# Last feed-forward of a two-layer hybrid backbone: three of its four groups by seven block products, one modulation unit moved

## The chip, the cores and the metric

The kernel runs on one core of one Trainium2 chip. The metric is device time in microseconds (us) of one execution; of several executions the median counts. All sums below are in us unless they say ns.

## The reference, cut to what matters

Two layers work on 768 tokens of width 1024: 256 context tokens and 512 latent tokens. Each layer is a feed-forward, a mixer (attention and a matrix memory) and a second feed-forward. The change concerns the very last feed-forward. There the context is no longer wanted, so it runs on the 512 latent tokens alone, and its output `y` closes the program through a norm, a gate and a residual sum:

```python
def swiglu(h, wg, wu, wd):
    return (jax.nn.silu(h @ wg) * (h @ wu)) @ wd

mod_x = (jax.nn.silu(c) @ w_mod[l] + b_mod[l]).reshape(bsz, N_MOD, 1, d)
y = swiglu(sandwich_in(h, m, sub, p), p['w_gate'][j], p['w_up'][j], p['w_down'][j])
x = h + 0.5 * m[:, 3 * sub + 2] * rms_norm(y, p['norm_post'][sub])
```

`w_gate` and `w_up` are 1024 x 2752, `w_down` is 2752 x 1024. `mod_x` is a matrix-vector product with a weight of 1024 x 9216 for each layer. It is cut into 18 units of 512 columns, and a unit into eight pieces of 128 rows.

## The kernel before

**Precision.** A product of two float32 matrices is made of three TensorE matmuls: both operands are split into a high half and a low remainder, and high x high, high x low and low x high are added (`three`, L2275 to L2277). So every weight tile passes ScalarE (`wsp` high: L1060 for a whole tile, L1074 for half a tile) and then VectorE (`wsp` low: L1579, L1590) before TensorE may use it. There are four raw tiles in flight (`raw`) and two split tiles (`wsp`).

**Tiling of a feed-forward.** Hidden units stand in 22 chunks of 128, in four groups of 5, 5, 5 and 7 chunks (the first has two chunks as a head, two whole ones and a half one). A group is an up phase (gate and up products of its chunks, the activation into `aT`) and a down phase (eight steps, one for each 128 output columns, two token halves a step, added up in `yF` by VectorE: L1725 in the first group, L1728 after it). Tokens stand in two halves of 384 columns; in the last feed-forward, of 256.

**Two ways through an up phase.** `chunk` is the classical one: eight blocks of 128 rows, two weights, two token halves, three matmuls each, so 96 matmuls a chunk. `seven` is a Winograd form of Strassen's scheme: the 2 x 2 block product (gate and up against upper and lower rows, two token halves) takes seven products of half a tile, of 12 matmuls each, so 84 a chunk. For it GpSimd (POOL) forms sums. `sums_of_inputs` makes 40 sums of the normalised input, once for each feed-forward, right after the input is ready (L868). `sums_of_weights` makes four sums of 128 x 512 for each chunk (L909, L913, L916, L920). The sums of the input are split by ScalarE and VectorE (L1203, L1818), one in the half chunk and three in the first down phase; they overlay `xT`, `yF` and others, so `xT` goes to a DRAM tensor (`spill`) at the start and comes back in the last down phase. VectorE puts the seven products together: L1864, L1867, L1871, L1872, L1878, L1880 and L1887 read a product in PSUM and a sum in SBUF, L1849 and L1884 multiply gate and up, L1853 makes the low remainder of the activation. `classical_groups` says how many groups of a feed-forward go the classical way; `has_sevens` follows from it.

**Modulation units.** VectorE makes a unit by 16 multiply-adds of 128 x 512 (`mod_tiles`, L1619 and L1622); two buffers of 512 KB hold its weight quarters, which SyncE's DMA queue (SP) loads in its own order between weight tiles (L683). When the last piece is added, TensorE turns the unit (`mod_turn`, L2337, eight transposes) and VectorE reduces it (L1629). The table `MOD_AT` says in which step of which phase pieces are made.

**What sets the order.** Every engine runs a list that the code writes out in order. It waits on semaphores and never passes one. In `seven` the waits that matter here are these. The low half of operand m+4 follows product m, since split tiles hold four operands. The third product of a chunk waits until L1887 of the chunk before has emptied its PSUM bank. The four sums of the next chunk's weights wait for the fourth, sixth and seventh low half of this chunk and the second of the next.

Of the kernel before, what the change touches and what calls it, by code (L numbers as in the profile page):

```python
# [41 lines left out]
L = 2  # L42
# [24 lines left out]
GROUPS = [(0, 5), (4, 5), (9, 5), (14, 7)]  # L67
UP_TILES = [5, 10, 10, 14]
SLOTS, OWN_SLOTS = 7, 5
QUARTERS = 7  # L70
def classical_groups(l, j): return {(0, 0): 2, (L - 1, 1): len(GROUPS)}.get((l, j), 1)
def has_sevens(l, j): return classical_groups(l, j) < len(GROUPS)
RAW, CONV, MODR, MODR0 = 4, 2, 2, 6
HW = 384
# [99 lines left out]
def strassen_tile(t):  # L174

    for l in range(L):
        for j in range(2):
            for g in range(classical_groups(l, j), len(GROUPS)):
                t0 = up_tile0(l, j, g)
                if t0 <= t < t0 + UP_TILES[g]:  # L180
                    return t0, GROUPS[g][1]
    return None
# [83 lines left out]
def seven_before(l, j, g):  # L266

    n = 0
    for ll in range(L):
        for jj in range(2):  # L270
            for gg in range(classical_groups(ll, jj), len(GROUPS)):
                if (ll, jj, gg) < (l, j, g):
                    n += GROUPS[gg][1]
    return n
# [84 lines left out]
def norm_orders():  # L359
# [14 lines left out]
    for l in range(L):  # L374
        for sub in range(3):
            walk(lead_steps(l, sub, "ACT"), None if (l, sub) == (0, 0) else (l, sub - 1) if sub else (l - 1, 2),
                 (l, sub))
            for k in range(KD):
# [14 lines left out]
UP, DOWN = 0, 1  # L393
# [4 lines left out]
    (0, 1): {(0, UP): [2, 2, 2, 2, 0, 0], (0, DOWN): [0, 0, 0, 2, 2, 2, 2, 0], (1, UP): [2, 2, 2, 2, 2],  # L398
             (1, DOWN): [2, 2, 2, 2, 2, 2, 2, 0], (2, UP): [2, 2, 2, 2, 2], (2, DOWN): [2, 2, 2, 2, 2, 2, 2, 0],
             (3, UP): [2, 2, 2, 2, 0, 0, 0]},  # L400
    (1, 1): {(0, UP): [2, 2, 2, 2, 0, 0], (1, UP): [2, 2, 2, 2, 0, 0, 0, 0, 0, 0]},
}
MOD_AT[1, 0] = MOD_AT[0, 1]
def mod_pieces(l, j, g, phase, step):
# [2505 lines left out]
```

## Time and profile before

| | us |
|---|---|
| median of 3 executions | 2950.05 |
| lowest, highest | 2943.40, 2950.11 |
| the profiled execution | 2945.03 |
| its span, first to last instruction | 2943.40 |
| TensorE (PE) busy in the span | 2779.9 (94%) |
| VectorE (DVE) busy | 2028.8 (69%) |
| ScalarE (ACT) busy | 1096.2 (37%) |
| GpSimd (POOL) busy | 806.1 (27%) |
| mean granted TensorE clock | 0.977 of 2.4 GHz |

The profiled execution is 1.6 longer than its span. The last feed-forward takes the stretch from about 2530 to the end: its head and first up phase to 2598.4, the first down phase to 2628.6, the second up phase to 2686.3, the third from 2714.7 to 2771.5, the fourth from 2799.9 to 2879.4. In these stretches a row of the trace gives the start, the duration, the engine, the line, and the tile that is written and those that are read. Matmuls are pipelined: a 256-column matmul has a duration of 281 ns but the next one starts 118 ns after it. The last feed-forward but one (the first one of the second layer, about 1600 to 2150) runs groups 2 to 4 by `seven` on 384-column halves and is the nearest thing in the trace to what the change makes of the last one.

### The profile page before, as it was taken

To read this page: it belongs to the slowest core of one execution; us is meant where nothing else is said; L and a number is where in the kernel's file an instruction comes from. 1 tells how busy PE (TensorE), PEld (TensorE's weight loads), DVE (VectorE), ACT (ScalarE), POOL (GpSimd) and SP (SyncE) were. 2 spreads that over 40 slices of the span, in tenths; PEclk is the share of its full clock that TensorE was granted. 3 is DMA by queue.
4 is the path that set the end of the run, shared out by engine and by line. 5 is a ranking of instruction groups with operands and counts; after the bars stand their busy time and mean duration, and the time that the engine had idled before them with its cause. 6 is when DMAs were issued, how large, how long until landed. Compare 5 with 4: busy or idle time off the path is not lost.

```text
span 2943.4 us, 44693 instructions
## 1 busy us (share of the span) xinstructions
PE 2779.9 (94%) x17096; PEld 2653.5 (90%) x17096; DVE 2028.8 (69%) x3481; ACT 1096.2 (37%) x1888; POOL 806.1 (27%) x619
## 2 busy tenths in 40 slices
PE   6999999989999889999999899999989998899998
PEld 5999999988878889999999799999978877899997
DVE  5876889657346677989886779888656447664434
ACT  3312324453443352324245333324444534522233
POOL 3700313240043275312225811313240123400002
PEclk8999999999999899999999999999999999999999
DMA  7444443442221342443435433443542412443333
GB/s 235 141 136 127 138 129 94 138 152 58 86 54 33 105 150 66 133 127 93 144 86 151 139 104 106 131 130 87 149 134 58 131 34 86 116 140 97 88 98 110
DMA packets 468063, 332.24 MB, mean 113 GB/s; under 512 B 36118, under 2 KB 419452, under 8 KB 467340
## 3 DMA queue, kind: packets, MB, share of 16 engines
q1 hardware_dynamic: 459280, 304.65, 35.4%
q10 hardware_dynamic: 8572, 24.74, 2.3%
q8 instruction: 136, 2.23, 0.3%
q14 instruction: 75, 0.61, 0.1%
HBM read 312.11 MB, written 17.22 MB: 112 GB/s over the span
## 4 chain that ended last, share of the span: by engine, by line
PE 72%; DVE 12%; issue 5%; POOL 4%; ACT 4%; DMA 2%; SPq 0%; POOLq 0%; ACTq 0%; DVEq 0%
PE ps L2275 21%; PE ps L2276 21%; PE ps L2277 21%; POOL scr L841 3%; ACT wsp L1060 2%; DVE wsp L1579 2%; DVE macc L1622 2%; PE ps L2700 2%; PE ps L2675 1%; PE ps L2676 1%; DVE hn L1685 1%; POOL wsp L850 1%; PE ps L2337 1%; ACT hn L1111 1%; PE ps L2687 1%
## 5 line engine op out<-in xcount | busy, mean ns | idle before, releaser
L2275 PE MATMUL ps<-hn,wsp 128*128 128x384 f32 (+1 forms) x2400 | 785.3, 327 | 44.0 <-DVE hn L1685 22.6
L2276 PE MATMUL ps<-hn,wsp 128*128 128x384 f32 (+1 forms) x2400 | 775.6, 323 | 0.0
L2277 PE MATMUL ps<-hn,wsp 128*128 128x384 f32 (+1 forms) x2400 | 774.6, 323 | 0.0
L1579 DVE TENSOR_TENSOR wsp<-raw,wsp 128x1024 fp32r<-128x1024 f32 (+2 forms) x304 | 350.8, 1154 | 339.7 <-ACT wsp L1060 338.3
L2275 PEld LDWEIGHTS ps<-hn,wsp 128*128 128x128 f32 x2400 | 459.5, 191 | 62.0 <-issue 25.0
L1060 ACT ACTIVATE wsp<-raw 128x1024 fp32r<-128x1024 f32 (+2 forms) x344 | 324.9, 944 | 466.4 <-PE ps L2277 256.7
L2276 PEld LDWEIGHTS ps<-hn,wsp 128*128 128x128 f32 x2400 | 460.3, 192 | 0.0
L2277 PEld LDWEIGHTS ps<-hn,wsp 128*128 128x128 f32 x2400 | 459.8, 192 | 0.0
L2275 PE MATMUL ps<-aT,wsp 128*128 128x384 f32 (+1 forms) x1344 | 439.7, 327 | 13.0 <-DVE wsp L1579 5.5
L2276 PE MATMUL ps<-aT,wsp 128*128 128x384 f32 (+1 forms) x1344 | 434.4, 323 | 0.0
L2277 PE MATMUL ps<-aT,wsp 128*128 128x384 f32 (+1 forms) x1344 | 434.2, 323 | 0.0
L1622 DVE SCALAR_TENSOR_TENSOR macc<-modw,silc,macc 128x512 f32<-128x512 f32 x448 | 349.0, 838 | 0.0
L841 POOL TENSOR_TENSOR scr<-scr 128x384 f32<-128x384 f32 (+1 forms) x168 | 174.7, 1043 | 582.1 <-ACT scr L1096 571.3
L2275 PEld LDWEIGHTS ps<-aT,wsp 128*128 128x128 f32 x1344 | 253.8, 189 | 20.7 <-DVE wsp L1579 8.0
L2276 PEld LDWEIGHTS ps<-aT,wsp 128*128 128x128 f32 x1344 | 253.9, 189 | 0.0
L2277 PEld LDWEIGHTS ps<-aT,wsp 128*128 128x128 f32 x1344 | 253.8, 189 | 0.0
L909 POOL TENSOR_TENSOR wsum<-raw 128x512 f32<-128x512 f32 x46 | 63.0, 1370 | 626.4 <-DMA raw<-in_ffn_w_up 545.7
L1074 ACT ACTIVATE wsp<-raw 128x512 fp32r<-128x512 f32 x184 | 115.9, 630 | 215.0 <-PE ps L2277 192.9
L1590 DVE TENSOR_TENSOR wsp<-raw,wsp 128x512 fp32r<-128x512 f32 x184 | 156.9, 853 | 43.8 <-ACT wsp L1074 43.5
L1074 ACT ACTIVATE wsp<-wsum 128x512 fp32r<-128x512 f32 x138 | 86.9, 630 | 118.1 <-PE ps L2277 98.7
L2275 PE MATMUL ps<-tD,wsp 128*128 128x384 f32 x368 | 124.2, 338 | 0.5 <-DVE wsp L1590 0.5
L949 POOL TENSOR_TENSOR decay<-decay,cst 128x1536 f32<-128x1536 f32 (+1 forms) x8 | 25.9, 3233 | 360.4 <-DVE qrT L2043 360.4
(288 smaller groups left out, 4860.9 us busy)
## 6 DMA issues: line engine op xcount, KB each, us to landing
modw<-in_w_mod SPq DMA_DIRECT2D x144, 512.0 KB, 3.7
raw<-in_ffn_w_gate SPq DMA_DIRECT2D x188, 256.0 KB, 3.4
raw<-in_ffn_w_up SPq DMA_DIRECT2D x188, 256.0 KB, 4.0
raw<-in_ffn_w_down SPq DMA_DIRECT2D x96, 256.0 KB, 3.0
raw<-in_ffn_w_down SPq DMA_DIRECT2D x128, 192.0 KB, 2.8
raw<-in_w_in SPq DMA_DIRECT2D x96, 256.0 KB, 3.1
raw<-in_w_out SPq DMA_DIRECT2D x64, 256.0 KB, 3.1
spill<-xT ACTq DMA_DIRECT2D x4, 3072.0 KB, 10.0
```

The source lines that it names most:

```text
L841: pool.tensor_tensor(acc[post][:, 0:w], acc[post][:, 0:w], sq2[i % NSQ][:, 0:w], ALU.add).then_inc(acc_done, 1)
L850: pool.tensor_tensor(wsp[:, cs, 1, 0:width], raw[:, slot, 0:width], wsp[:, cs, 0, 0:width].bitcast(F32), ALU.subtract).then_inc(wlo_done, 1)
L909: pool.tensor_tensor(wsum[:, 0], up[:, 0:W], up[:, W:2 * W], ALU.add).then_inc(wsum_done, 1)
L1060: act.activation(wsp[:, t % 2, 0, 0:width], raw[:, t % RAW, 0:width], ACT.Copy).then_inc(whi_done, 1)
L1074: act.activation(wsp[:, (t0 + z // 2) % 2, 0, z % 2 * W:(z % 2 + 1) * W], src, ACT.Copy).then_inc(whi_done, 1)
L1579: dve.tensor_tensor(wsp[:, t % 2, 1, 0:width], raw[:, t % RAW, 0:width], wsp[:, t % 2, 0, 0:width].bitcast(F32), ALU.subtract).then_inc(wl ...
L1590: dve.tensor_tensor(wsp[:, (t0 + z // 2) % 2, 1, at], src, wsp[:, (t0 + z // 2) % 2, 0, at].bitcast(F32), ALU.subtract).then_inc(wlo_done, 1)
L1622: ins = dve.scalar_tensor_tensor(out=macc[:, v], in0=w, scalar=silc[:, v, k:k + 1], in1=macc[:, v], op0=ALU.mult, op1=ALU.add)
L2275: pe.matmul(dst, w(0), x(0), start=first, stop=False)
L2276: pe.matmul(dst, w(0), x(1), start=False, stop=False)
L2277: return pe.matmul(dst, w(1), x(0), start=False, stop=last)
L2700: ins = pe.matmul(ps[:, 6 + i % 2, 0:VD], ptb[:, i % 2, s], va[:, s, h * VD:(h + 1) * VD], start=s == 0, stop=s == ns - 1)
```

## The change

`classical_groups` now gives 1 for the last feed-forward, as for the others but the very first; before it gave 4. Groups 2 to 4 of the last feed-forward (17 chunks) thus run through `seven`, and with `has_sevens` the sums, their splits, the spill of `xT` and its return come along. The eight pieces of its second modulation unit move from the second up phase to steps 3 to 6 of the first down phase.

```diff
-def classical_groups(l, j): return {(0, 0): 2, (L - 1, 1): len(GROUPS)}.get((l, j), 1)
+def classical_groups(l, j): return 2 if (l, j) == (0, 0) else 1
 def has_sevens(l, j): return classical_groups(l, j) < len(GROUPS)
...
-    (1, 1): {(0, UP): [2, 2, 2, 2, 0, 0], (1, UP): [2, 2, 2, 2, 0, 0, 0, 0, 0, 0]},
+    (1, 1): {(0, UP): [2, 2, 2, 2, 0, 0], (0, DOWN): [0, 0, 0, 2, 2, 2, 2, 0]},
```

VectorE in steps 3 to 5 of the first down phase. L1725 empties one token half, L1579 splits a tile of `w_down` (640 columns) or of the next up phase (1024). Before:

```order
L1725 COPY yF<-ps 128x256 x2
L1579 TENSOR_TENSOR wsp<-raw,wsp 128x640
L1725 COPY yF<-ps 128x256 x2
L1579 TENSOR_TENSOR wsp<-raw,wsp 128x1024
L1725 COPY yF<-ps 128x256 x2
```

After:

```order
L1622 SCALAR_TENSOR_TENSOR macc<-modw,silc,macc 128x512 x2
L1725 COPY yF<-ps 128x256
L1579 TENSOR_TENSOR wsp<-raw,wsp 128x640
L1725 COPY yF<-ps 128x256
L1622 SCALAR_TENSOR_TENSOR macc<-modw,silc,macc 128x512 x4
L1725 COPY yF<-ps 128x256
L1579 TENSOR_TENSOR wsp<-raw,wsp 128x640
L1725 COPY yF<-ps 128x256
L1622 SCALAR_TENSOR_TENSOR macc<-modw,silc,macc 128x512 x4
```

Four multiply-adds now stand between the emptying of the first and of the second token half of each of these steps.

VectorE in a whole chunk of the second up phase, in the middle of the group. Before:

```order
L1579 TENSOR_TENSOR wsp<-raw,wsp 128x1024 x2
L1777 TENSOR_TENSOR scr<-ps,scr 128x256
L1781 TENSOR_TENSOR aT<-scr,aT 128x256
L1777 TENSOR_TENSOR scr<-ps,scr 128x256
L1781 TENSOR_TENSOR aT<-scr,aT 128x256
```

After, the second part of a chunk, from the first product of three to the last (the first part is seven rows: L1590, L1849, L1590, L1853, L1864, L1867, L1590):

```order
L1871 TENSOR_TENSOR scr<-ps,scr 128x256
L1872 TENSOR_TENSOR scr<-ps,scr 128x256
L1590 TENSOR_TENSOR wsp<-raw,wsp 128x512
L1590 TENSOR_TENSOR wsp<-wsum,wsp 128x512
L1878 TENSOR_TENSOR scr<-ps,scr 128x256
L1880 TENSOR_TENSOR scr<-ps,scr 128x256
L1590 TENSOR_TENSOR wsp<-raw,wsp 128x512
L1884 TENSOR_TENSOR scr<-scr 128x256
L1590 TENSOR_TENSOR wsp<-wsum,wsp 128x512
L1887 TENSOR_TENSOR scr<-ps,scr 128x256
```

Six rows of work a chunk became eighteen, seven of them reading PSUM and eleven reading SBUF alone.

GpSimd after the last split of the last feed-forward's head. Before, the next rows belong to the closing norm:

```order
L850 TENSOR_TENSOR wsp<-raw,wsp 128x1024
L841 TENSOR_TENSOR scr<-scr 128x256 x7
L850 TENSOR_TENSOR wsp<-raw,wsp 128x896
L841 TENSOR_TENSOR scr<-scr 128x256 x3
L850 TENSOR_TENSOR wsp<-raw,wsp 128x896
```

After:

```order
L850 TENSOR_TENSOR wsp<-raw,wsp 128x1024
L868 TENSOR_TENSOR tF<-hn 128x256 x4
L868 TENSOR_TENSOR tS<-hn 128x256 x4
L868 TENSOR_TENSOR tF<-tF,tS 128x256 x4
L868 TENSOR_TENSOR tS<-hn 128x256 x4
L868 TENSOR_TENSOR tF<-hn 128x256 x4
L868 TENSOR_TENSOR tS<-tS,tF 128x256 x4
```

Forty input sums and 68 weight sums (four for each of 17 chunks) stand where GpSimd had nothing to do.

## Rows read from the trace of the kernel before

**Rows 1.** Windows: stretch and length, busy (count) by engine, clock, DMA share, GB/s.

```profile
2561.60:2565.00 3.40, 3.39 (x16) 3.40 (x17) 1.85 (x3) 1.36 (x2) 0.00 (x0) 0.51 0.56 154
2714.70:2771.50 56.80, 56.80 (x483) 56.80 (x482) 19.93 (x29) 16.88 (x29) 0.00 (x0) 1.00 0.30 86
1980.90:2084.60 103.70, 103.70 (x597) 103.14 (x597) 87.91 (x143) 43.47 (x80) 32.49 (x24) 1.00 0.28 81
```

**Rows 2.** Groups of instructions by form, 2575 to 2880: count, busy, mean ns, idle before.

```profile
L1579 DVE TENSOR_TENSOR wsp<-raw,wsp 128x640 fp32r<-128x640 f32 x24 | 19.8, 826 | 18.8 <-ACT wsp L1060 18.8
...
L1777 DVE TENSOR_TENSOR scr<-ps,scr 128x256 f32<-128x256 f32 x38 | 16.1, 424 | 28.0 <-PE ps L2277 28.0
L1781 DVE TENSOR_TENSOR aT<-scr,aT 128x256 fp32r<-128x256 f32 x37 | 15.7, 425 | 17.9 <-ACT aT L1191 17.9
```

**Rows 3.** Timeline of two chunks by seven, 384 columns: start, duration, engine, line, tiles.

```profile
2048.64 1.30 POOL L916 TENSOR_TENSOR raw<-raw 128x512 f32<-128x512 f32 x1 [0.65 <-DVE wsp L1590]
...
2049.41 1.07 DVE L1590 TENSOR_TENSOR wsp<-raw,wsp 128x512 fp32r<-128x512 f32 x1
...
2057.06 1.30 POOL L909 TENSOR_TENSOR wsum<-raw 128x512 f32<-128x512 f32 x1 [2.92 <-DVE wsp L1590]
...
2057.27 1.50 DVE L1853 TENSOR_TENSOR aT<-scr,aT 128x384 fp32r<-128x384 f32 x1
2058.69 0.68 DVE L1590 TENSOR_TENSOR wsp<-raw,wsp 128x512 fp32r<-128x512 f32 x1
2059.30 0.54 DVE L1849 TENSOR_TENSOR scr<-scr 128x384 f32<-128x384 f32 x1
...
2061.21 1.49 POOL L913 TENSOR_TENSOR wsum<-wsum,raw 128x512 f32<-128x512 f32 x1 [2.86 <-DVE wsp L1590]
...
2061.46 0.55 DVE L1864 TENSOR_TENSOR scr<-ps,scr 128x384 f32<-128x384 f32 x1
...
2062.11 0.56 DVE L1867 TENSOR_TENSOR scr<-ps,scr 128x384 f32<-128x384 f32 x1
```

**Rows 4.** Timeline of two first up phases (384 columns, to 1690.82; the last), then idle groups.

```profile
1677.38 5.79 DVE L1622 SCALAR_TENSOR_TENSOR macc<-modw,silc,macc 128x512 f32<-128x512 f32 x4
...
1679.73 6.28 POOL L868 TENSOR_TENSOR tF<-hn,tF 128x384 f32<-128x384 f32 x4
...
1690.82 1.57 PE L2337 MATMUL ps<-cst,macc 128*128 128x128 f32 x8 [3.96 <-DVE macc L1622]
...
2570.94 1.23 DVE L1579 TENSOR_TENSOR wsp<-raw,wsp 128x1024 fp32r<-128x1024 f32 x1 [0.52 <-ACT wsp L1060]
...
2588.73 2.74 DVE L1622 SCALAR_TENSOR_TENSOR macc<-modw,silc,macc 128x512 f32<-128x512 f32 x4
...
2591.71 1.04 PE L2337 MATMUL ps<-cst,macc 128*128 128x128 f32 x8
...
L1579 DVE TENSOR_TENSOR wsp<-raw,wsp 128x1024 fp32r<-128x1024 f32 x4 | 4.9, 1226 | 3.6 <-ACT wsp L1060 3.6
...
L1781 DVE TENSOR_TENSOR aT<-scr,aT 128x256 fp32r<-128x256 f32 x2 | 0.8, 425 | 1.0 <-ACT aT L1191 1.0
```

**Rows 5.** Timeline of the first down phase on 384 columns, with its modulation unit.

```profile
1720.44 1.75 DVE L1818 TENSOR_TENSOR hn<-tS,hn 128x1536 fp32r<-128x1536 f32 x1
...
1726.36 2.73 DVE L1622 SCALAR_TENSOR_TENSOR macc<-modw,silc,macc 128x512 f32<-128x512 f32 x4
...
1729.86 0.74 ACT L1060 ACTIVATE wsp<-raw 128x640 fp32r<-128x640 f32 x1 [5.62 <-DMA raw<-in_ffn_w_down]
1734.46 0.74 ACT L1060 ACTIVATE wsp<-raw 128x640 fp32r<-128x640 f32 x1 [3.86 <-DMA raw<-in_ffn_w_down]
...
1738.23 1.43 POOL L909 TENSOR_TENSOR wsum<-raw 128x512 f32<-128x512 f32 x1 [46.60 <-DMA raw<-in_ffn_w_up]
```

**Rows 6.** PE timeline, 384 columns: hand-over from products by seven to a down phase.

```profile
1820.57 0.44 PE L2275 MATMUL ps<-aT,wsp 128*128 128x384 f32 x1 [0.60 <-DVE aT L1853]
...
2093.72 0.45 PE L2275 MATMUL ps<-aT,wsp 128*128 128x384 f32 x1 [1.44 <-DVE wsp L1579]
```

## The prediction

> **What bounds the kernel now.** I read the windows first, to see which engine is never idle in the stretches that change. In the third up phase PE is busy for 56.80 of 56.80 at full clock, with DVE at 16.88 [rows 1]: PE paces it. Five chunks of 96 matmuls make 480, so a matmul costs 56.8 / 480 = .1183 and a classical chunk 56.8 / 5 = 11.36. On 384 columns groups by seven also have PE busy from end to end, but DVE at 43.47 and POOL at 32.49 of 103.70 [rows 1]. A third fewer columns shorten PE's products, but the weight work of ACT, DVE and POOL (128x512 a half tile) stays as it is. So the question is not what PE saves, but whether DVE keeps up, and the timeline and the groups by form price its work.
>
> **The change part by part.** The sum is made against the profiled execution (2945.03; span 2943.40); the median of the runs is 2950.05, so I carry the difference over as a share. Positive means slower.
>
> *1. Seventeen chunks by seven.* PE alone would need 84 x .1183 = 9.94 a chunk, 1.42 less than 11.36; 17 of those are 24. DVE in such a chunk has seven low halves and eleven operations on 256 columns. A low half of .68 lets the next start .61 later (2058.69 to 2059.30 [rows 3]); a 256-column operation lasts .424 [rows 2], by the same overlap about .34 from start to start. Operations that depend on the one just ahead cost more: L1867 begins .65 after L1864, which lasts .55 [rows 3], so .10 over its duration; .18 a chunk. That is 7 x .61 + 11 x .34 + .18 = 8.19, under 9.94.
>
> But POOL's sums hold DVE up. L909 starts at 2057.06; L1853, which reads two tiles of SBUF, runs 1.50 from 2057.27 where its kind takes .55. It ends at 2058.77, so it was let go at 2058.22, which is 1.17 after the sum's start. After L916 at 2048.64 a low half takes 1.07 for .68, so it too is let go 1.17 after the start. L1864 starts inside L913 and takes its plain .55: it reads PSUM [rows 3]. So I take it that a sum stops DVE for 1.17 unless what comes next reads PSUM. With the order of the changed kernel: behind the first sum stands L1887 (.34), then L1853, with about 1.1 of the hold left; behind the second L1853, already under way, and two operations on PSUM, about .3 left; behind the third and fourth two operations on PSUM (.68), about .65 left each. Together 2.7, so 8.19 + 2.7 = 10.9 a chunk. DVE then paces the chunk, and PE waits at the third product for L1887 of the chunk before. The first chunk of a group has its work ready (9.94). 3 x 9.94 + 14 x 10.9 = 182.4 for 17 x 11.36 = 193.1: **-10.7**. Ends: -24 if PE paces all; with four holds in full, 8.19 + 4 x 1.17 = 12.9 a chunk and 3 x 9.94 + 14 x 12.9 = 210, +17. I take the value between, since the rows show holds broken by PSUM readers.
>
> *2. The first up phase.* POOL has nothing to do there now; it gets the forty sums of the input. On 384 columns such sums overlie the first modulation unit: four multiply-adds take 5.79 [rows 4] for the undisturbed 2.73 [rows 5], +.77 each, and PE waits 3.96 at `mod_turn` [rows 4]. In the last feed-forward DVE runs from the low half's end, 2572.1, to the last multiply-add, 2591.5 [rows 4]: 19.4. Of it 4.0 are waits (3.6 and 1.0, less the .52 before 2570.94 [rows 4]); 15.3 are work. On 256 columns a sum holds .77 x 256/384 = .50. Some 17 holds lie in the way: 8.5; with 17 x .09 = 1.5 for operations that now start one by one (the .10 of [rows 3]) and .9 for holds of the two low halves before, less the 4.0 and some .4 of slack before `mod_turn` that absorb it, PE turns the unit 6.5 later. A hole of 4 costs clock: in the window at 2561.60, behind a hole of 2.68, the granted clock is .51, the lower of two levels (1.2 for 2.4 GHz), and 16 matmuls take 3.4 instead of 1.9 [rows 1]: +1.5. **+8.0** (5 to 10).
>
> *3. The first down phase with the unit.* A step of 28 matmuls takes 28 x .1183 = 3.31. DVE now has two emptyings, a low half of 640 columns (.826 [rows 2], .75 to the next) and four multiply-adds (2.73 [rows 5], 2.66 to the next): 2 x .34 + .75 + 2.66 = 4.1 in steps 3 to 6, starting 1.2 late behind L1818, the split of the input's sums (1.75 for 1536 columns [rows 5], a third less here). Nor is SP free to load ahead: its queue holds quarters of the modulation weight, which wait for pieces, ahead of weight tiles. On 384 columns step 4's pieces end at 1729.09 and the next down tile reaches ACT at 1734.46, 5.4 later; the first up tiles reach POOL at 1738.23, 9.1 later [rows 5]. There a step is 28 x .174 = 4.9 long and hides most of that; here 3.31 does not. Counted from the moment at which step 3's first half is ready: its pieces end at 3.7 (.34, 2.66, and .7 still felt of L1818's 1.2), step 4's one DVE step later at 7.75; the tile of step 7 lands at 13.15 and is split by 14.7; step 6's pieces, with .34 for a half emptied before them and 1.05 lost to the first weight sum, end at 18.75; its second half is emptied (.34), step 7's second half runs (1.66), and that is emptied some .65 after: 21.4. Without the unit the same point is at 4.5 x 3.31 = 14.9, and .95 of turning the unit only moves here from the second up phase. 21.4 - 15.85 = 5.55, and .3 at the third product: **+5.9** (3 to 8).
>
> *4. Hand-overs.* From products by seven to a down phase PE waits .60 and 1.44 on 384 columns, for the last activation and the last low half [rows 6]. With DVE in arrears I take the upper end, 1.2 + 1.2 + 1.5: **+3.9** (1.8 to 4.5). Now PE goes over without a stop.
>
> *5. Clock in the first down phase.* Several holes follow one another there. I allow one more stretch at .51 of 16 to 20 matmuls, 1.5 to 2 by the same window [rows 1]: **+2.0** (0 to 4).
>
> *6. At no price.* Spilling and returning `xT` (2 MB each way) goes by ACT's own queue while the DMA share is about .3 [rows 1]; nobody waits for it before the last down phase. If that cover is gone, PE waits for the return at the closing norm. Taking the unit out of the second up phase gives nothing, since PE did not wait there.
>
> Sum: -10.7 + 8.0 + 5.9 + 3.9 + 2.0 = +9.1, so 2954.1 for the profiled execution; +.31% on 2950.05 gives **2959**.
>
> **The rivals.** *PE keeps the pace in the sevens.* The holds then fall into waits that DVE has anyway. It decides when a DVE chunk is at most some 10.2 (holds of 2 instead of 2.7). Then term 1 is about -24: the sum is -4.7, about 2945. For it: on 384 columns PE is 100% busy in spite of the same sums [rows 1]. Against it: there DVE has 14.6 a chunk, and 43.47 of 103.70.
>
> *The stages ahead of the first seven cost little.* If the two first phases absorb all but 4 of their 15.9 (terms 2, 3 and 5), because pieces and sums of the input miss each other and tiles land early: -10.7 + 4 + 3.9 = -2.8, about 2947. For it: DVE has 4.0 of waits in the up phase [rows 4]. Against it: PE's 3.96 at 1690.82.
>
> *Both together*: -24 + 4 + 3.9 = -16, about 2933. This is the side on which the change does what its name says.
>
> *A sum holds DVE for its whole length* (slower side). The sums last 1.30 to 1.49 [rows 3], .13 to .32 more than the 1.17 that I counted; four times the mean of .225 is .9 a chunk, 11.8 in all, so 14 x .9 = 13 more: about 2972. It decides where DVE has no wait left, above 9.94. Groups 2 to 4 then cost more than classical chunks of 11.36. For it: L868's sums take 6.28 / 4 = 1.57 where multiply-adds meet them [rows 4], so both sides pay. Against it: both measured holds end at 1.17. The Trainium skill, "SBUF — State Buffer", section "Who interferes with whom", says that whoever issues first gets the pair of ports that VectorE shares with GpSimd for the whole instruction, and that a VectorE instruction with two SBUF inputs meets a GpSimd one that reads SBUF. By that rule the sum would be that of this rival, about 2972; the trace agrees on who is held, and shows 1.17 of 1.30.
>
> **How the numbers follow.** The forecast, chance .48, straddles the bound of .3% (about what a measurement of this kernel can tell from no change: 2941.2 to 2958.9): .24 slower, .24 the same. PE keeps the pace: .12 (.08 same, .04 faster). First stages hidden: .14 (.10 same, .04 faster). Both: .08, faster. Whole-length holds: .18, slower. Faster .16, same .42, slower .42. For the range I leave out the case of both (.08) and the upper end of the holds: 2940 to 2974.
>
> **What would show it.** In the changed profile, chunks of groups 2 to 4 that start 10.9 apart (9.94 for the first rival, 11.8 for the last), with PE waiting about 1 a chunk for VectorE at L1887 or L1590, and L1853 twice as long as its kind; a wait of over 4 at `mod_turn`; a first down phase of some 36 instead of 30.2, with ACT waiting for tiles of `w_down`; 1.2 to 1.5 at each hand-over. I am wrong by the most if PE is 99% busy in the sevens, or if DVE waits for PE there at all.

## The result and the profile after

The changed kernel takes 2955.95 (median of 6 executions, 2948.3 to 2961.82), the kernel before in the same comparison 2947.94 (2943.4 to 2950.11). The ratio is 1.0033, 95% interval 1.0021 to 1.0045: slower by 8 by the medians, by about 10 by the ratio. Run again beside other kernels it gave 2954.36 for 2945.73, ratio 1.0031 (1.0018 to 1.0043).

The profiled execution took 2961.82, its span 2960.2, 16.8 more than the span before. Not all of that is the change's. Up to the last feed-forward the engines run the same list in both kernels, yet its first matmul starts at 2530.43 in the profile before and at 2540.85 after. So I count from that first matmul. From there to the end it is 412.97 before and 419.33 after, +6.4. The stages in it, each from its first matmul to the first of the next:

| stage | before | after | forecast | measured |
|---|---|---|---|---|
| head and first up phase | 67.82 | 76.19 | +8.0 | +8.4 |
| first down pass | 30.33 | 35.64 | +7.9 | +4.5, with .8 of a turn that only moved left out |
| 17 chunks of groups 2 to 4 | 193.2 (the turn left out) | 182.1 | -10.7 | -11.1 |
| second and third down pass | 2 x 28.40 | 2 x 29.66 | +2.4 | +2.5 |
| last down pass to the end | 64.02 | 66.09 | +1.5 | +2.1 |
| sum | 412.97 | 419.33 | +9.1 | +6.4 |

The windows of the changed kernel (stretch and length, then busy time with count for PE, PEld, DVE, ACT, POOL, then clock, DMA share, GB/s): the turn of the unit and what follows it, the first down pass, then groups 2 to 4.

```profile
2607.90:2617.00 9.10, 9.10 (x56) 9.10 (x57) 4.70 (x8) 2.79 (x5) 0.52 (x1) 0.69 0.37 110
2617.00:2652.70 35.70, 29.42 (x235) 27.88 (x234) 28.98 (x46) 10.62 (x15) 4.40 (x3) 1.00 0.45 117
2652.70:2706.50 53.80, 51.04 (x422) 50.02 (x421) 52.02 (x90) 27.47 (x56) 23.14 (x18) 1.00 0.29 83
2736.20:2789.40 53.20, 50.79 (x422) 49.98 (x421) 49.30 (x86) 27.65 (x56) 21.44 (x16) 1.00 0.29 83
2819.10:2894.10 75.00, 71.29 (x591) 70.07 (x590) 70.82 (x121) 38.99 (x80) 32.01 (x24) 1.00 0.33 93
```

The answer to [rows 1] stands in the last three. PE, busy 56.80 of 56.80 in the third up phase before, is busy 50.79 of 53.20, and VectorE, 16.88 there, is busy 49.30. VectorE has taken over the pace. One chunk in VectorE's timeline, with GpSimd's four sums below it (start, duration, engine, line, tiles), answers [rows 3]:

```profile
2677.04 0.41 DVE L1887 TENSOR_TENSOR scr<-ps,scr 128x256 f32<-128x256 f32 x1
2677.38 0.41 DVE L1853 TENSOR_TENSOR aT<-scr,aT 128x256 fp32r<-128x256 f32 x1
2677.79 1.78 DVE L1590 TENSOR_TENSOR wsp<-raw,wsp 128x512 fp32r<-128x512 f32 x1
...
2681.28 0.42 DVE L1867 TENSOR_TENSOR scr<-ps,scr 128x256 f32<-128x256 f32 x1
2681.62 0.93 DVE L1590 TENSOR_TENSOR wsp<-wsum,wsp 128x512 fp32r<-128x512 f32 x1
...
2683.14 1.34 DVE L1590 TENSOR_TENSOR wsp<-raw,wsp 128x512 fp32r<-128x512 f32 x1
...
2685.66 1.41 DVE L1590 TENSOR_TENSOR wsp<-raw,wsp 128x512 fp32r<-128x512 f32 x1
...
2687.94 0.41 DVE L1887 TENSOR_TENSOR scr<-ps,scr 128x256 f32<-128x256 f32 x1
```

```profile
2677.72 1.30 POOL L909 TENSOR_TENSOR wsum<-raw 128x512 f32<-128x512 f32 x1 [2.08 <-DMA raw<-in_ffn_w_up]
2680.65 1.35 POOL L913 TENSOR_TENSOR wsum<-wsum,raw 128x512 f32<-128x512 f32 x1 [1.63 <-DVE wsp L1590]
2682.63 1.30 POOL L916 TENSOR_TENSOR raw<-raw 128x512 f32<-128x512 f32 x1 [0.62 <-DVE wsp L1590]
2685.22 1.31 POOL L920 TENSOR_TENSOR wsum<-raw,wsum 128x512 f32<-128x512 f32 x1 [1.29 <-DVE wsp L1590]
```

From L1887 to L1887 it is 10.90, and no row of VectorE in between shows idle time. Four low halves are long for their .68: by 1.10, .25, .66 and .73, together 2.74. Each meets a sum: the first one ends at 2679.57 and needs .68, so it was let go at 2678.89, 1.17 after the sum's start; 2687.07 - .68 = 2686.39 is again 1.17 after its sum. L1867, which starts inside L913, takes its plain .42: it reads PSUM.

On PE the waits answer to [rows 4] and [rows 6]: the turn of the unit; the third product of that chunk; two hand-overs to a down pass.

```profile
2607.89 1.97 PE L2337 MATMUL ps<-cst,macc 128*128 128x128 f32 x8 [4.84 <-DVE macc L1622]
...
2677.51 0.38 PE L2275 MATMUL ps<-hn,wsp 128*128 128x256 f32 x1 [0.59 <-DVE scr L1887]
...
2709.11 0.39 PE L2275 MATMUL ps<-aT,wsp 128*128 128x256 f32 x1 [0.99 <-DVE aT L1853]
...
2901.80 0.39 PE L2275 MATMUL ps<-aT,wsp 128*128 128x256 f32 x1 [1.55 <-DVE wsp L1579]
```

The first row is followed by a stretch at the lower clock (.69 on the mean of 2607.90 to 2617.00, above): the eight transposes take 1.97 where they took 1.04 [rows 4].

### The profile page after: what moved, and what is told of

The parts are those of the page before. It is cut to its first block, busy times and chain, and to the rows that moved or that the text cites. A ratio compares the mean times of both kernels' runs of the same rounds, so it can differ in the third digit from the quotient of the medians.

```text
span 2960.2 us, 44968 instructions
## 1 busy us (share of the span) xinstructions
PE 2775.6 (94%) x16892; PEld 2644.0 (89%) x16892; DVE 2146.9 (73%) x3689; ACT 1139.6 (38%) x1994; POOL 941.1 (32%) x727
## 4 chain that ended last, share of the span: by engine, by line
PE 68%; DVE 15%; issue 5%; ACT 5%; POOL 5%; DMA 2%; SPq 0%; POOLq 0%; ACTq 0%; DVEq 0%
PE ps L2275 20%; PE ps L2277 19%; PE ps L2276 19%; POOL scr L841 3%; ACT wsp L1060 2%; DVE wsp L1579 2%; DVE macc L1622 2%; DVE wsp L1590 2%; PE ps L2700 2%; PE ps L2675 1%; PE ps L2676 1%; DVE hn L1685 1%; POOL wsp L850 1%; PE ps L2337 1%; PE ps L2687 1%
## 5 line engine op out<-in xcount | busy, mean ns | idle before, releaser
L2275 PE MATMUL ps<-hn,wsp 128*128 128x384 f32 (+1 forms) x2128 | 713.2, 335 | 50.7 <-DVE hn L1685 20.8
L2276 PE MATMUL ps<-hn,wsp 128*128 128x384 f32 (+1 forms) x2128 | 702.1, 330 | 0.0
L2277 PE MATMUL ps<-hn,wsp 128*128 128x384 f32 (+1 forms) x2128 | 701.1, 329 | 0.0
L1579 DVE TENSOR_TENSOR wsp<-raw,wsp 128x1024 fp32r<-128x1024 f32 (+2 forms) x270 | 311.5, 1154 | 266.6 <-ACT wsp L1060 264.9
L2275 PEld LDWEIGHTS ps<-hn,wsp 128*128 128x128 f32 x2128 | 410.5, 193 | 72.3 <-issue 24.2
L1060 ACT ACTIVATE wsp<-raw 128x1024 fp32r<-128x1024 f32 (+2 forms) x310 | 289.3, 933 | 462.5 <-PE ps L2277 250.3
L2276 PEld LDWEIGHTS ps<-hn,wsp 128*128 128x128 f32 x2128 | 411.3, 193 | 0.0
L2277 PEld LDWEIGHTS ps<-hn,wsp 128*128 128x128 f32 x2128 | 411.2, 193 | 0.0
L909 POOL TENSOR_TENSOR wsum<-raw 128x512 f32<-128x512 f32 x63 | 86.8, 1378 | 760.2 <-DMA raw<-in_ffn_w_up 668.0
L1590 DVE TENSOR_TENSOR wsp<-raw,wsp 128x512 fp32r<-128x512 f32 x252 | 228.8, 909 | 51.6 <-ACT wsp L1074 51.0
L1074 ACT ACTIVATE wsp<-raw 128x512 fp32r<-128x512 f32 x252 | 158.4, 629 | 256.5 <-PE ps L2277 217.8
L1074 ACT ACTIVATE wsp<-wsum 128x512 fp32r<-128x512 f32 x189 | 118.8, 628 | 135.9 <-PE ps L2277 111.8
L2275 PE MATMUL ps<-tD,wsp 128*128 128x384 f32 (+1 forms) x504 | 162.5, 322 | 0.5 <-DVE wsp L1590 0.5
L2277 PE MATMUL ps<-tD,wsp 128*128 128x384 f32 (+1 forms) x504 | 162.5, 322 | 0.0
```

The costliest lines, as they stand in the source:

```text
L909: pool.tensor_tensor(wsum[:, 0], up[:, 0:W], up[:, W:2 * W], ALU.add).then_inc(wsum_done, 1)
L1060: act.activation(wsp[:, t % 2, 0, 0:width], raw[:, t % RAW, 0:width], ACT.Copy).then_inc(whi_done, 1)
L1074: act.activation(wsp[:, (t0 + z // 2) % 2, 0, z % 2 * W:(z % 2 + 1) * W], src, ACT.Copy).then_inc(whi_done, 1)
L1579: dve.tensor_tensor(wsp[:, t % 2, 1, 0:width], raw[:, t % RAW, 0:width], wsp[:, t % 2, 0, 0:width].bitcast(F32), ALU.subtract).then_inc(wl ...
L1590: dve.tensor_tensor(wsp[:, (t0 + z // 2) % 2, 1, at], src, wsp[:, (t0 + z // 2) % 2, 0, at].bitcast(F32), ALU.subtract).then_inc(wlo_done, 1)
L2275: pe.matmul(dst, w(0), x(0), start=first, stop=False)
```

## Experiments

The theory is that of the prediction: GpSimd's sums hold VectorE whenever it reads two tiles of SBUF, and this sets the pace of the chunks and of the first up phase; the moved unit and its tiles cost the first down pass. Times of a stage below count from the first matmul of the last feed-forward, as in the table. Line numbers are each kernel's own.

**Shorter weight sums.** In `sums_of_weights`:

```diff
-                    pool.tensor_tensor(wsum[:, 0], up[:, 0:W], up[:, W:2 * W], ALU.add).then_inc(wsum_done, 1)
+                    pool.tensor_tensor(wsum[:, 0, 0:V], up[:, 0:V], up[:, W:W + V], ALU.add).then_inc(wsum_done, 1)
...
```

> The changed kernel with GpSimd's four weight sums a chunk cut from 512 to 64 columns in the last feed-forward (all but the very first chunk by seven), so that the products are not the reference's; every instruction and wait of the other engines stays. Theory (the sums' holds set the pace): a chunk falls from 10.85 to 9.94 to 10.1, PE waits at the third product go, PE is busy 98% or more in groups 2 to 4, and the time falls by 14 x .8 to .9 = 11 to 13, to about 2944. Rival (VectorE's eighteen operations themselves, or the chain product, L1887, next product, set the pace): a chunk stays at 10.6 to 10.9 and the time within 3 of the changed kernel's 2956.

Measured: 2942.56, ratio .9985 (.9976 to .9995) against the kernel before, 14 under the changed kernel by the two ratios. V in the edit is 64 columns, but 512 for the very first chunk by seven. The window of the third up phase and a part of a chunk on VectorE, with sums of .33 for 1.30:

```profile
2728.50:2778.50 50.00, 50.00 (x423) 49.84 (x422) 40.55 (x86) 28.13 (x56) 5.42 (x16) 1.00 0.31 89
```

```profile
2670.49 0.42 DVE L1890 TENSOR_TENSOR scr<-ps,scr 128x256 f32<-128x256 f32 x1
2670.82 0.42 DVE L1856 TENSOR_TENSOR aT<-scr,aT 128x256 fp32r<-128x256 f32 x1
2671.49 0.84 DVE L1593 TENSOR_TENSOR wsp<-raw,wsp 128x512 fp32r<-128x512 f32 x1 [0.26 <-ACT wsp L1077]
...
2676.98 0.69 DVE L1593 TENSOR_TENSOR wsp<-wsum,wsp 128x512 fp32r<-128x512 f32 x1 [0.50 <-ACT wsp L1077]
```

PE is busy 50.00 of 50.00, most chunks are 9.96 apart (some 10.06 to 10.18), and VectorE, with the same operations, now waits for ScalarE. Eighteen operations alone do not set the pace; the length of the sums does. The hand-overs to the second and third down pass do not change: PE waits .99 at each, as in the changed kernel.

**Shorter input sums.** In `sums_of_inputs`, for 24 of the forty:

```diff
-                    pool.tensor_tensor(dst[:, k, 0:w], a, b, op).then_inc(tsum_done, 1)
+                    z = 16 if (l, j) == (L - 1, 1) and n[0] // 4 in (2, 3, 5, 6, 7, 9) else w
+                    n[0] += 1
+                    pool.tensor_tensor(dst[:, k, 0:z], a[:, 0:z], b[:, 0:z], op).then_inc(tsum_done, 1)
```

> The changed kernel with 24 of the forty input sums of the last feed-forward cut from 256 to 16 columns, so that the products are not the reference's; GpSimd is then through before the modulation pieces begin. Theory (input sums hold the multiply-adds): four multiply-adds take 2.7 to 2.8 again for 4.6, PE's wait at the turning of the unit (5.0) goes, the stretch at the lower clock behind it too, and the time falls by 6 to 8, to about 2949. Rival (the pieces are late because weight quarters or tiles come late): the wait at the unit stays above 3 and the time falls by less than 3.

Measured: 2946.61, ratio 1.0003 (.9994 to 1.0013), 9 under the changed kernel by the ratios. Multiply-adds of VectorE here, and the turn:

```profile
2593.00 2.73 DVE L1624 SCALAR_TENSOR_TENSOR macc<-modw,silc,macc 128x512 f32<-128x512 f32 x4
...
2595.79 1.09 PE L2339 MATMUL ps<-cst,macc 128*128 128x128 f32 x8 [0.53 <-DVE macc L1624]
```

In the changed kernel the same four take 4.59:

```profile
2603.24 4.59 DVE L1622 SCALAR_TENSOR_TENSOR macc<-modw,silc,macc 128x512 f32<-128x512 f32 x4
```

(4.59 - 2.73) / 4 = .47 each, for .50 in the prediction. The first up phase ends at 68.06 for 76.19. The loss of that stage is the input sums meeting the pieces, and the clock behind the hole that they make. The first down pass is 36.67 here, 1.0 longer than in the changed kernel: it has a stretch at the lower clock, of which more below.

**The unit moved, nothing else.** In the kernel before, only the table:

```diff
-    (1, 1): {(0, UP): [2, 2, 2, 2, 0, 0], (1, UP): [2, 2, 2, 2, 0, 0, 0, 0, 0, 0]},
+    (1, 1): {(0, UP): [2, 2, 2, 2, 0, 0], (0, DOWN): [0, 0, 0, 2, 2, 2, 2, 0]},
```

> The kernel before with the second modulation unit moved into the first down pass and nothing else: all groups classical, no sums, no spill. Theory (pieces between the two emptyings and the tiles queued behind them cost the first down pass): ScalarE waits 5 to 7 for tiles of w_down, the pass is 4 to 6 longer of which .95 only moved, +3 to +5 in all, about 2952. Rival (the splits of the input's sums, L1818, which this kernel does not have, cause the loss there): +0 to +1, about 2948.5.

Measured: 2949.34, ratio 1.0011 (1.0002 to 1.0021), +3.2 by the ratio. ScalarE waits as [rows 5] had shown on 384 columns:

```profile
2624.79 0.74 ACT L1060 ACTIVATE wsp<-raw 128x640 fp32r<-128x640 f32 x1 [5.35 <-DMA raw<-in_ffn_w_down]
2628.95 0.74 ACT L1060 ACTIVATE wsp<-raw 128x640 fp32r<-128x640 f32 x1 [3.42 <-DMA raw<-in_ffn_w_down]
```

The pass is 33.3 for 30.33, of which .85 is the turn: a net 2.1, under the 3 that were expected, and less than half of the changed kernel's 4.5. But the pass of the kernel before has a stretch at the lower clock ahead of the pieces, which this run has not (shown below). From the end of step 3's first half to the next group's first product all three run at the full clock. There it is 14.91 before, 19.41 here and 21.50 in the changed kernel; without the turn the unit alone costs 3.65, the changed kernel 5.74. So the unit alone is nearly two thirds of the loss.

The rest has two places. Some .9 arises at step 3: in the changed kernel VectorE begins the pieces 1.6 after that half for .5 here, since L1818 stands ahead of them. And 1.1 arises at the last pieces, which the first weight sums hold (3.79 for 2.73), so that PE waits longer for the turn. In the changed kernel, and then in this run:

```profile
2631.33 1.22 DVE L1818 TENSOR_TENSOR hn<-tS,hn 128x1024 fp32r<-128x1024 f32 x1
...
2650.10 0.44 PE L2337 MATMUL ps<-cst,macc 128*128 128x128 f32 x2 [1.39 <-DVE macc L1622]
```

```profile
2633.59 0.33 PE L2337 MATMUL ps<-cst,macc 128*128 128x128 f32 x1 [0.25 <-DVE macc L1622]
```

**The unit in the second down pass.** In the changed kernel `(1, DOWN)` for `(0, DOWN)`, the same steps.

> The changed kernel with the second modulation unit in steps 3 to 6 of the second down pass for the first. Theory (the unit costs the first down pass, and in the second, where tiles of 640 columns and nothing else are split, VectorE has more than 1 of slack a step): the first down pass falls to 30 to 31 and the second grows by 1 to 3, the time falls by 2 to 4, to about 2953. Rival (the same loss wherever the pieces stand between two emptyings, since a step is 3.31 and VectorE needs 4.1): first pass 31, second 33 to 34, time unchanged at about 2956.

Measured: 2952.94, ratio 1.0024 (1.0015 to 1.0034), 2.6 under the changed kernel by the ratios. The first pass falls to 29.3, the second grows from 29.66 to 32.9. Both expectations have a part: 6.3 come back in the first, 3.3 are lost in the second, of which .85 is the turn. Another 2.6 are lost in the group behind it (55.8 for 53.2), where PE waits 1.09 and .77 for low halves.

**The first weight sum by VectorE.** In `seven`, behind the first low half (GpSimd leaves that sum out but for a group's first chunk):

```diff
+                    if (l, j) == (L - 1, 1) and i + 1 < G:
+                        tu, W = t0 + 2 * i + 3, KD // 2 * P
...
+                        dve.tensor_tensor(wsum[:, 0], raw[:, tu % RAW, 0:W], raw[:, tu % RAW, W:2 * W], ALU.add
+                                          ).then_inc(wsum_done, 1)
```

> The changed kernel with the first of the four weight sums of a chunk (of every chunk but a group's first, in the last feed-forward) made by VectorE, behind the first low half of the chunk ahead. Theory (a sum on GpSimd that meets VectorE's two-SBUF operations holds it for 1.1 there, a sum of its own costs VectorE .61): more work for VectorE makes the chunk shorter, 10.85 to about 10.4, and the time falls by 14 x .5 = 7, to about 2949. Rival (VectorE's amount of work is the bound and holds fall into waits): a chunk grows to 11.4 and the time by 8, to about 2964.

Measured: 2949.07, ratio 1.0013 (1.0004 to 1.0023), 5 to 6 under the changed kernel by the ratios. VectorE does one operation more a chunk (L1865), and the low half that took 1.78 takes .69:

```profile
2668.66 0.69 DVE L1591 TENSOR_TENSOR wsp<-raw,wsp 128x512 fp32r<-128x512 f32 x1
2669.27 0.42 DVE L1850 TENSOR_TENSOR scr<-scr 128x256 f32<-128x256 f32 x1
2669.61 0.69 DVE L1865 TENSOR_TENSOR wsum<-raw 128x512 f32<-128x512 f32 x1
```

Chunks are 10.40 to 10.43 apart in 9 of the 11 steady steps and 10.76 to 10.77 in the other two. More work for VectorE and a shorter chunk: this tells the hold from the amount of work.

**Both units later.** In the changed kernel, one piece a step:

```diff
-    (1, 1): {(0, UP): [2, 2, 2, 2, 0, 0], (0, DOWN): [0, 0, 0, 2, 2, 2, 2, 0]},
+    (1, 1): {(1, DOWN): [1, 1, 1, 1, 1, 1, 1, 1], (2, DOWN): [1, 1, 1, 1, 1, 1, 1, 1]},
```

> The changed kernel with both modulation units of the last feed-forward spread over the second and the third down pass, one piece a step. Theory (in the first up phase and the first down pass the multiply-adds meet the input sums and the two emptyings; with 1.33 for 2.66 a step VectorE stays inside 3.31): the stretch from the start of the last feed-forward to the first product by seven falls from 111.8 to 97 to 98, each later down pass grows by 1 to 1.5, chunks stay at 10.85: 11 to 13 less, about 2944, faster than both. Rival (the input sums hold the splits of the weights enough to make PE wait without any multiply-adds): the stretch falls by less than 8, about 2950.

Measured: 2949.72 for 2943.95 before, ratio 1.0017 (1.0008 to 1.0026): 4 to 5 under the changed kernel for 11 to 13 expected. The first half of the expectation holds: the first product by seven stands at 98.3 for 111.8. The second fails: from the first matmul of the second down pass to the next group it is 34.5 for 29.66, and the third 34.8. The pass itself is not slow; its end is:

```profile
2711.97 1.72 PE L2337 MATMUL ps<-cst,macc 128*128 128x128 f32 x8 [3.28 <-DVE macc L1622]
```

The last piece stands behind two low halves that the next group's first sums hold (1.44 and 1.40), and the clock behind the hole is low (.58 from 2711.90 to 2716.00).

**Both edits, and the control.** The units later and the first sum by VectorE; and the units later in the kernel before.

> The two edits together: both modulation units spread over the second and third down pass, and the first weight sum of a chunk by VectorE. Theory: the two gains add, 12 + 7 = 19 less than the changed kernel, about 2937, which is .996 of the kernel before. Rival (the shorter chunks run into ScalarE or the weight tiles, or the sum waits for its tile): under 14 less, 2942 or more.

> The kernel before (all groups of the last feed-forward classical) with both modulation units spread over its second and third down pass, one piece a step. Theory (there PE never waited for a piece, so that taking the units from where they stood gives nothing): within 2 of the kernel before. Rival (the units cost the first up phase something there too, and the gain of the runs with later units comes from that): 3 or more faster.

Measured: 2946.37, ratio 1.0005 (.9996 to 1.0014), so 8 under the changed kernel by the ratios, not 19; at the ends of both down passes PE waits 3.3 for the turn, as above. The control: 2947.63, ratio 1.0007 (.9998 to 1.0016). Where every group is classical, places of the units are worth nothing that these runs can tell.

**Earlier steps.** The units end in step 5 of their passes, with the first sum by VectorE, and without:

```diff
-    (1, 1): {(1, DOWN): [1, 1, 1, 1, 1, 1, 1, 1], (2, DOWN): [1, 1, 1, 1, 1, 1, 1, 1]},
+    (1, 1): {(1, DOWN): [1, 2, 1, 2, 1, 1, 0, 0], (2, DOWN): [1, 2, 1, 2, 1, 1, 0, 0]},
```

> Both units in the second and third down pass and the first weight sum by VectorE, as in the run with both edits, but the last piece of a unit stands in step 5 of its pass for step 7. Theory (there the last pieces and low halves met the first weight sums of the next group, and PE waited 3.3 for the turning of the unit and then ran at the lower clock; in step 5 GpSimd has not begun): each of the two passes falls from 33.1 to 30.6 (29.7 and .9 for the turn), the next group from 52.4 and 75.6 to 52.0 and 73.5: 7 to 8 less than that run, about 2938, and faster than the kernel before by 8 to 10. Rival (two pieces in a step of 3.31 push VectorE behind and the wait comes at the next step): passes stay at 32 to 33 and the time at 2944 to 2947.

> The same places of the units, with all weight sums on GpSimd as in the changed kernel. Theory: as the run beside it, with chunks of 10.85 for 10.4, so 4 to 6 slower than it, about 2943, .2% under the kernel before. Rival: no difference between the two beyond 2, if shorter chunks only lengthen the hand-overs.

Measured: 2940.42, ratio .9980 (.9971 to .9988), and 2941.14, ratio .9982 (.9973 to .9991). Both are faster than both kernels of this case. The second down pass and the group behind it, with the sum by VectorE:

```profile
2685.90:2718.10 32.20, 30.22 (x251) 29.49 (x250) 26.88 (x47) 7.47 (x12) 6.02 (x4) 1.00 0.52 142
2718.10:2770.10 52.00, 50.88 (x423) 50.07 (x422) 47.77 (x90) 28.23 (x56) 15.70 (x12) 1.00 0.36 105
```

The clock is full and the group takes 52.0, as expected. The pass takes 32.2 (the third one 31.7), which is nearer to the rival's 32 to 33 than to the 30.6 expected: two pieces in a step make PE wait once for an emptying (.9, L1729). The last feed-forward to the end takes 405.69 and 408.95, for 412.97 before. The 3.3 between the two stand in the stages of their profiles; their medians differ by .7, which the runs can't tell from nothing, so the 4 to 6 expected between them are not shown.

**The changed kernel again.**

> The changed kernel once more. Theory (up to the last feed-forward both kernels run the same list, and the 10.4 that the first profile of the changed kernel is late there differ from run to run): the last feed-forward and the end take 419.3 within .3 again, its start lies anywhere between 2527 and 2541, and the ratio is 1.0025 on both sides of its interval. Rival (the change slows earlier stages too): the start is again 8 or more later than 2530.

Measured: ratio 1.0031, as told above. The last feed-forward starts at 2533.18 and takes 419.06. In the profiles of the other runs it starts between 2527.3 and 2536.6. So the 10.4 by which the first two profiles differ ahead of it are not the change's.

## Why the prediction was right

Forecast +9.1 on the profiled execution and 2959 in the median, in a range of 2940 to 2974; measured +6.4 in the stage that changed and 2955.95. By the bound of .3% the ratio, 1.0033, lies just on the slower side of the border, on which the forecast itself lay; its interval takes in both sides. The range would have held no change at all as well, so the terms are the test.

*Chunks by seven (-10.7 forecast, -11.1 measured).* Counted on PE from a chunk's first product to the next one's, a group's first chunk takes 9.96 (10.47 in the second group) and the others 10.75 to 10.93, for 9.94 and 10.9. The sum of holds was 2.7, and is 2.74 in the chunk shown. One place was mostly wrong: in that chunk the first sum starts when its tile lands (2677.72, released by a DMA), not at the low half before L1887, and so holds a low half and not L1853. Of the 14 first sums with a chunk ahead of them, nine hold a low half, three L1853 (1.48 to 1.52) and two L1849. The price is the same, since it falls on an operation with two tiles in SBUF either way. The experiments on shorter sums and on the sum by VectorE show the cause; the rival in which PE keeps the pace is out (its sum, by the way, is 9.1 + 10.7 - 24 = -4.2, not -4.7). So is that of whole-length holds: the holds end 1.17 to 1.22 after the start of sums of 1.30 to 1.35. Other sums of the changed kernel last up to 1.74, and there too the hold ends .13 to .14 before the sum. The rule of the Trainium skill, "SBUF — State Buffer", section "Who interferes with whom", that a VectorE instruction with two inputs in SBUF meets a GpSimd instruction that reads SBUF, and one with at most one such input does not, is what the rows here show; "for the whole instruction" overstates the hold by .13 in the profile's terms.

*First up phase (+8.0, +8.4).* Its parts traded: the turn came 5.8 late for 6.5, the clock cost 2.6 for 1.5, since the hole was 5.1 from start to start and the lower level lasted longer. With both units later (all forty sums, no pieces here) the stage takes 67.74, as in the kernel before: it is the meeting of the two that costs.

*First down pass (+5.9 and +2.0 for the clock, +4.5 measured).* The clock is the term that failed. Both passes begin with the same wait of PE, and behind it the kernel before ran at the lower level:

```profile
2601.86 0.39 PE L2357 MATMUL ps<-aT,wsp 128*128 128x256 f32 x1 [2.03 <-DVE aT L1781]
```

```profile
2602.90:2606.10 3.20, 3.20 (x17) 3.20 (x17) 1.30 (x4) 0.74 (x1) 0.00 (x0) 0.51 0.03 8
```

The changed kernel did not:

```profile
2620.66 0.50 PE L2357 MATMUL ps<-aT,wsp 128*128 128x256 f32 x2 [2.04 <-DVE aT L1781]
```

```profile
2620.60:2624.00 3.40, 3.34 (x28) 3.35 (x29) 1.99 (x6) 2.54 (x4) 0.00 (x0) 1.00 0.33 94
```

Up to the end of step 3's first half the pass takes 15.41 before and 14.15 after. So the clock gave 1.3 back where term 5 took 2.0; the waits later in the pass, up to 1.39, lowered nothing (1.00 over 2617.00 to 2652.70). The prediction had read a low stretch in the first up phase and not this one. It is not a mark of either kernel: of the 13 profiles, which all have this wait (2.02 to 2.04), five show the lower level behind it and eight do not, and the run with the unit alone, with the list of the kernel before up to step 3, is among the eight.

Term 3 held: 5.74 for the 5.55 of the walk. In the changed kernel:

```profile
2636.32 2.73 DVE L1622 SCALAR_TENSOR_TENSOR macc<-modw,silc,macc 128x512 f32<-128x512 f32 x4
...
2646.25 3.79 DVE L1622 SCALAR_TENSOR_TENSOR macc<-modw,silc,macc 128x512 f32<-128x512 f32 x4
```

```profile
2644.40 0.74 ACT L1060 ACTIVATE wsp<-raw 128x640 fp32r<-128x640 f32 x1 [3.50 <-DMA raw<-in_ffn_w_down]
```

Step 4's pieces end at 2639.05, the tile of step 7 reaches ScalarE at 2644.40, 5.35 later (forecast 5.4), and step 6's pieces, 1.06 longer than undisturbed (1.05), end at 2650.04, 11.0 later (11.0). Its last step had the wrong terms and the right sum: .34 and .65 for emptying the last two halves do not lie in PE's way, since it goes from the last half straight to the next group's first product, but the turn of the unit, .85, does. That .99 and .85 nearly cancel was luck. The walk's own parts are borne out too: less 1.05 for the weight sum and .7 for L1818 it leaves 3.8 for the unit, and the run with the unit alone shows 3.65.

*Hand-overs (+3.9, +3.5 by PE's waits).* .99 twice and 1.55, for 1.2, 1.2 and 1.5. Each is a wait that the kernel before did not have. The reason given, VectorE in arrears, is not shown: with short weight sums VectorE waits for others, and PE still waits .99 twice. Some .5 more arise in the closing norm, at a clock of .50 (2945.30 to 2950.00); in the second profile of the changed kernel it is 1.00 there, and the last stage .55 shorter.

*What the profile before hid.* Two of its stretches at the lower clock, 2561.60 [rows 1] and 2602.90, came or stayed away by chance. With the same list up to there, the run with only the unit moved shows neither; for the first:

```profile
2567.55:2571.15 3.60, 3.44 (x28) 3.38 (x29) 2.00 (x4) 1.70 (x4) 0.00 (x0) 1.00 0.53 146
```

It ends its first up phase at 66.3, 1.5 earlier, and step 3's first half another 1.5 earlier. Against it the changed kernel's first up phase is 9.9 longer, at the upper end of term 2's 5 to 10. The first profile of the changed kernel has neither stretch. Counted from a kernel before without them, the change costs some 9 in its stage, where the medians show 8 and the ratios 9 to 10. One profile of each kernel cannot tell 6.4 from 9; that the forecast of 9.1 and the medians agree so closely is in part luck, since term 5 counted a clock loss in the wrong kernel.

## What to carry to other kernels

When an engine becomes cheaper by a scheme that adds work elsewhere, ask first how that work scales: here the columns fell by a third, while the half tiles of weights to be split and summed stayed, so what TensorE paces on 384 columns VectorE paces on 256. Count for the busy engine its own work and what another engine keeps it from, hold by hold in the order of the program; work in operations that read PSUM, or one sum more on the held engine, can cost less than the hold that they cover or replace. A scheme that shortens the long groups may need its neighbours moved before it pays: the same products by seven were .33% slower than the kernel before with the modulation units in the first up phase and the first down pass, and .2% faster with them in later down passes, ended before the next group's first sums.

## What had not been expected of the hardware

One more operation on VectorE made the chunk shorter, 10.85 to 10.41, since a sum of .69 on VectorE replaced a hold of 1.10. Whether a stretch ran at the lower or the full clock changed from one execution to the next with the same instructions, at two places of the last feed-forward, and each moved what follows by 1.5. A hole of 5.1 was followed by the lower level for 5.5 more, one of 2.02 to 2.04 by such a stretch in five profiles (3.2 at .51 in the kernel before) and by none in eight.
